# Order of SyncE's tile loads, two staging buffers for masked products, small transfers moved to SyncE, and VectorE's order among the gate rows, in a decoder layer on one core

### What does this kernel compute?

```python
proj = rms_norm(x, ln1_g) @ w_in               # q, k, v | pr (1792 columns) | g_att, g_rwkv
o_att = attend(q, k, v)                        # 3 groups x 4 heads, bands of 128 keys, dilations 1, 4, 16
# RWKV: xs = p + mu * (prev - p); r, k, v, wl, al, gl = split(xs)
def step(S, inp):                              # per token, 8 heads, S is 64 x 64
    sa = einsum('bhij,bhj->bhi', S, na_t)
    S = S * w_t[:, :, None, :] + sa[..., None] * nb_t[:, :, None, :] + v_t[..., None] * k_t[:, :, None, :]
    return S, einsum('bhij,bhj->bhi', S, r_t)
# group norm of y, bonus, gate; then
merged = sigmoid(g_att) * y_att + sigmoid(g_rwkv) * y_rwkv
x = x + merged @ w_o
x = x + conv_ffn(rms_norm(x, ln2_g))           # w_up, a convolution of 3 taps, silu gate, w_down
```

### Which lines change?

1. SyncE's tile loads: the gains become `load_gains(i)`, and stand behind `load_last_products(i)`.
2. `nqs` becomes two buffers, `nqs[k % 2]`, each with its own semaphore. SyncE stores k = 1 to 3 behind the weight load of row 11 + 3c.
3. The sample's small transfers (new rows of the caches, `srow`, `sym`, `wkvs`, the nine stores of the attention) go from ScalarE to SyncE, among the weight loads of rows 21, 24 and 27 and behind the loads of tile 1; `load_blocks` goes from row 22 to row 21. `sym` now stands ahead of `wkvs`.
4. VectorE: `sample_scores` stands ahead of the sample's vectors; `inverted` is cut at 8 and 22 instead of 16, with the first part ahead of the recurrence; the reduction of `sample_attended` becomes a tree of seven sums and an eighth.
5. TensorE and ScalarE: the sample's steps stand at other gate pieces.
6. In the tiles `scores` of unit 1 go ahead of `joined(i, 1)` on both engines.

The diff, with the pure removals of item 3 left out:

```diff
+        nqs1 = mb.put("nqs1", [P, 2, 2, 2, P])
...
-                    for k, row in enumerate((10, 11, 12, 12)):
+                    for k, row in enumerate((10, 11, 11, 11)):
...
-                if n == 22:
+                if n == 21:
                     load_blocks()
+                    sp.wait_ge(sem("z_loaded"), 16 * 51)
+                    for g in range(G):
+                        rows_ = slice(32 * g, 32 * g + 32)
+                        for kv, t in (("k", skn), ("v", svn)):
+                            sp.dma_start(outs[f"{kv}c{g}"][:, (127, 511, 512)[g]].rearrange("b (h j) -> b h j", j=HD),
+                                         t[rows_]).then_inc(sem("z_rows_stored"), 16)
+                if n == 24:
+                    sp.wait_ge(sem("u_act"), U_ACT.index("u_row5") + 1)
+                    for half in range(2):
+                        for q in range(6):
+                            sp.dma_start(srow[half * HD:(half + 1) * HD, q],
+                                         svec[:, q].rearrange("b (h j) -> b h j", j=HD)).then_inc(sem("u_spread"), 16)
+                if n == 27:
+                    sp.wait_ge(sem("u_step"), 9)
+                    for half in range(2):
+                        sp.dma_start(sym[:].rearrange("b (h i) -> b h i", i=HD)[:, :, half * 32:(half + 1) * 32],
+                                     syo[half * HD:(half + 1) * HD]).then_inc(sem("u_ygathered"), 16)
+                    sp.dma_start(outs["wkvs"], sst[:].rearrange("p i j -> p (i j)")).then_inc(sem("wkvs_stored"), 16)
...
+            def load_gains(i):
+                slot, cols = i % 2, slice(i * P, (i + 1) * P)
                 if i >= 2:
                     sp.wait_ge(sem("dve_tail"), step("o_ready", i - 2))
...
             load_last_products(0)
+            load_gains(0)
             load_tile(1)
+            load_gains(1)
+            sp.wait_ge(sem("z_out"), 1)
+            for g in range(G):
+                rows_ = slice(32 * g, 32 * g + 32)
+                sp.dma_start(ao[g, S:T, 0:256].rearrange("b (h j) -> b h j", j=HD), sso[rows_])\
+                    .then_inc(sem("z_stored"), 16)
+                for c in range(2):
+                    sp.dma_start(ao[g, S:T, 256 + 4 * c:260 + 4 * c].unsqueeze(2), snm[rows_, c:c + 1], **slow)\
+                        .then_inc(sem("z_stored"), 16)
             weights(B_RO // 2, B_RO // 2 + 1)
             for i in range(1, NT):
                 if i >= 2:
                     load_tile(i)
                 load_inverse(i)
                 load_last_products(i)
+                if i >= 2:
+                    load_gains(i)
...
                 dve.wait_ge(sem("p_pe"), prep(P_PE, f"f{k}", c))
-                dve.wait_ge(sem("nq_stored"), 16 * (4 * c + k))
+                dve.wait_ge(sem(f"nq_stored{k % 2}"), 16 * (2 * c + k // 2))
...
-                nc.vector.tensor_reduce(sso[:], skc[:].rearrange("p k j -> p j k"), AX.X, ALU.add).then_inc(sem("z_out"), 1)
+                for n in (64, 32, 16, 8, 4, 2, 1):
+                    link(TT_(skc[:, 0:n], skc[:, 0:n], skc[:, n:2 * n], ALU.add))
+                TT_(sso[:], skc[:, 0], skc[:, 128], ALU.add).then_inc(sem("z_out"), 1)
...
                 attend(attended, i, 0)
+                attend(scores, i, 1)
                 joined(i, 1)
                 masked(i, 0)
-                attend(scores, i, 1)
...
             TT_(s4[:, 0], s4[:, 3], s4[:, 3], ALU.mult).then_inc(sem("u_dve"), 1)
+            sample_scores()
             dve.wait_ge(sem("u_act"), U_ACT.index("u_len") + 1)
...
-            sample_scores()
...
+            inverted(0, 8)
             dve.wait_ge(sem("u_spread"), 16 * 12)
...
-            inverted(0, 16)
+            inverted(8, 22)
...
-            inverted(16, BL - 1)
+            inverted(22, BL - 1)
```

TensorE (ScalarE's places move with them by 1 or 2 pieces):

```diff
-            gate_pieces(11, 12)
+            gate_pieces(11, 14)
             pe.wait_ge(sem("u_act"), U_ACT.index("u_sgl") + 1)
...
-            gate_pieces(12, 13)
+            gate_pieces(14, 15)
             pe.wait_ge(sem("u_dve"), U_DVE.index("u_kk_squared") + 1)
...
-            gate_pieces(13, 18)
+            gate_pieces(15, 20)
             pe.wait_ge(sem("u_dve"), U_DVE.index("u_vectors") + 1)
...
-            gate_pieces(18, 23)
+            gate_pieces(20, 25)
...
-            gate_pieces(23, 32)
+            gate_pieces(25, 32)
```

More of the change, by code:

```diff
@@ L267, in program @@
         snm = mb.put("snm", [96, 2])
-        nqs = mb.put("nqs", [P, 2, 2, 2, P])
+        nqs0 = mb.put("nqs0", [P, 2, 2, 2, P])
         assert mb.at <= after_big, mb.at - after_big
+        nqs = nqs0, nqs1
         mb = Map(nc, big)
@@ L463, in store_products @@
                 sp.dma_start(nq_d[2 * k:2 * k + 2, :, 2 * c:2 * c + 2].rearrange("i p h a t -> p i (h a t)"),
[L464 removed]
+                             nqs[k % 2][:].rearrange("p i h a t -> p i (h a t)")).then_inc(sem(f"nq_stored{k % 2}"), 16)
             def load_blocks():
@@ L471, in load_blocks @@
                 sp.wait_ge(sem("p_pe"), prep(P_PE, "f3", 3))
-                sp.wait_ge(sem("nq_stored"), 16 * 16)
+                for n in range(2):
+                    sp.wait_ge(sem(f"nq_stored{n}"), 16 * 8)
                 for h in range(RH):
@@ L502, in load_tile @@
                     sp.dma_start(dst, prep_d[a].rearrange("c p t -> p c t")[:, :, cols]).then_inc(sem(f"t_loaded{slot}"), 16)
+            def load_gains(i):
+                slot, cols = i % 2, slice(i * P, (i + 1) * P)
                 if i >= 2:
                     sp.wait_ge(sem("dve_tail"), step("o_ready", i - 2))
-                for dst, a in ((gain, G1), (plus, G2)):
+                for dst, a in ((tin[slot][4], G1), (tin[slot][5], G2)):
                     sp.dma_start(dst[:], prep_d[a].rearrange("c p t -> p c t")[:, :, cols])                        .then_inc(sem(f"g_loaded{slot}"), 16)
@@ L1022, in _ @@
             nc.scalar.activation(s4[:, 1], ssg[:, 0:4], ACT.Exp, scale=-DECAY).then_inc(sem("u_act"), 1)
[L1023 to L1028, removed]
+            gates(17, 22)
             for q in range(6):
@@ L1031, in _ @@
                 nc.scalar.activation(svec[:, q], bank[2 + q][0:NS, :], ACT.Copy).then_inc(sem("u_act"), 1)
[L1032 to L1037, removed]
+            gates(22, 23)
             act.wait_ge(sem("z_max"), 1)
@@ L1040, in _ @@
             nc.scalar.activation(ssc[:], ssc[:], ACT.Exp, bias=snm[:, 0:1], accum_out=snm[:, 1:2]).then_inc(sem("z_exp"), 1)
[L1041 to L1047, removed]
+            gates(23, 34)
             act.wait_ge(sem("pe_sample"), step("mm_uy", 0))
@@ L1062, in _ @@
             act.wait_ge(sem("z_out"), 1)
[L1063 to L1067, removed]
-                    act.dma_start(ao[g, S:T, 256 + 4 * c:260 + 4 * c].unsqueeze(2), snm[rows_, c:c + 1], **slow)\
-                        .then_inc(sem("z_stored"), 16)
             rwkv(0, before=False)
@@ L1366, in filled @@
                 dve.wait_ge(sem("p_pe"), prep(P_PE, f"f{k}", c))
-                dve.wait_ge(sem("nq_stored"), 16 * (4 * c + k))
+                dve.wait_ge(sem(f"nq_stored{k % 2}"), 16 * (2 * c + k // 2))
                 mask = cst[:, CST["su"][0]:CST["su"][0] + 2 * P].unsqueeze(1).broadcast_to([P, 2, 2 * P])
                 for n, b in enumerate(((6, 7), (4, 5))[k % 2]):
-                    last = TT_(nqs[:, :, n].rearrange("p i a t -> p i (a t)"),
+                    last = TT_(nqs[k % 2][:, :, n].rearrange("p i a t -> p i (a t)"),
                                bank[b][:].rearrange("p (i x) -> p i x", i=2), mask, ALU.mult)
```

14 lines of the change are left out of this document (6 added, 8 removed).

### Where does the old version spend its time?

One profiled execution on the slowest core, in us unless ns is written; L12 is line 12 of the kernel. 1 busy time (PEld: TensorE's weight loads), 2 busy tenths in 40 slices (PEclk: granted clock), 3 DMA queues, 4 the chain that ended last, 5 costly groups with the idle time before them and its releaser, 6 DMA issues.

```text
span 2241.7 us, 31217 instructions
## 1 busy us (share of the span) xinstructions
PE 1954.6 (87%) x12454; PEld 1869.5 (83%) x12454; DVE 1033.1 (46%) x1232; ACT 484.4 (22%) x843; POOL 511.8 (23%) x318
## 2 busy tenths in 40 slices
PE   0899999778888968878788377999999999999998
PEld 0899998667788957877777276999999999999998
DVE  6566106656248935444444367654454545430000
ACT  3233123334021113222223101222222211210000
POOL 1122222111133310000000021333322222243332
PEclk9999999899888978778888698999999999999999
DMA  3122232333365642142222323433333322255321
GB/s 141 48 85 75 70 82 59 121 123 125 141 161 168 180 166 59 51 125 69 66 71 69 127 95 120 151 114 122 113 122 113 120 101 93 76 227 195 95 85 51
DMA packets 170891, 245.18 MB, mean 109 GB/s; under 512 B 59536, under 2 KB 127296, under 8 KB 169792
## 3 DMA queue, kind: packets, MB, share of 16 engines
q1 hardware_dynamic: 111776, 132.89, 19.2%
q10 hardware_dynamic: 59024, 110.99, 14.5%
HBM read 173.52 MB, written 89.13 MB: 117 GB/s over the span
## 4 chain that ended last, share of the span: by engine, by line
PE 80%; DVE 7%; DMA 4%; ACT 3%; ACTq 2%; issue 2%; SPq 2%; POOL 1%; DVEq 0%; POOLq 0%
PE bank L1890 47%; PE bank L2372 11%; PE bank L1938 3%; PE bank L2098 2%; PE bank L2115 2%; PE bank L1958 2%; PE bank L2130 2%; PE bank L2300 1%; DMA nq<-nq 1%; PE bank L2195 1%; PE bank L2147 1%; SPq L516 1%; ACT sc L922 1%; PE bank L2188 1%; PE bank L1908 1%
## 5 line engine op out<-in xcount | busy, mean ns | idle before, releaser
L1890 PE MATMUL bank<-ahi,whi 128*128 128x344 f32 x2064 | 680.8, 330 | 28.5 <-DVE alo L1259 23.9
L1890 PE MATMUL bank<-ahi,wlo 128*128 128x344 f32 x2064 | 663.7, 322 | 0.0
L1890 PE MATMUL bank<-alo,whi 128*128 128x344 f32 x2064 | 663.2, 321 | 0.0
L576 POOL TENSOR_SCALAR whi<-wraw 128x1024 fp32r<-128x1024 f32 x130 | 156.9, 1207 | 1288.4 <-PE bank L1890 909.9
L1890 PEld LDWEIGHTS bank<-ahi,whi 128*128 128x128 f32 x2064 | 392.2, 190 | 44.9 <-DVE alo L1259 24.9
L1890 PEld LDWEIGHTS bank<-alo,whi 128*128 128x128 f32 x2064 | 392.0, 190 | 5.3 <-issue 2.7
L1890 PEld LDWEIGHTS bank<-ahi,wlo 128*128 128x128 f32 x2064 | 391.5, 190 | 0.0
L578 POOL TENSOR_TENSOR wlo<-wraw,whi 128x1024 fp32r<-128x1024 f32 x130 | 321.9, 2476 | 10.8
L1812 DVE TENSOR_TENSOR ug<-bank,nrs 128x344 f32<-128x344 f32 x132 | 67.9, 515 | 231.1 <-PE bank L1890 229.7
L2372 PE MATMUL bank<-hhi,whi 128*128 128x344 f32 x528 | 168.2, 320 | 1.7 <-DVE yst L1869 1.1
L2372 PE MATMUL bank<-hhi,wlo 128*128 128x344 f32 x528 | 168.0, 319 | 0.0
(11 more groups left out here) (314 smaller groups left out, 3003.1 us busy)
## 6 DMA issues: line engine op xcount, KB each, us to landing
wraw<-in_wst SPq DMA_DIRECT2D x136, 512.0 KB, 3.3
hloT<-hlo_st ACTq DMA_DIRECT2D x22, 516.0 KB, 2.7
hlo<-hloT ACTq DMA_DIRECT2D x22, 516.0 KB, 10.1
gT<-stage ACTq DMA_DIRECT2D x16, 516.0 KB, 3.6
stage<-gT ACTq DMA_DIRECT2D x16, 516.0 KB, 3.4
nq<-nqs SPq DMA_DIRECT2D x16, 512.0 KB, 2.9
nq<-nq SPq DMA_DIRECT2D x16, 512.0 KB, 4.8
out_qkT<-stage ACTq DMA_DIRECT2D x12, 516.0 KB, 2.7
```

The costliest lines, as they stand in the source:

```text
L576: nc.gpsimd.tensor_scalar(whi[:, s], wraw[:, s], 1.0, 0.0, ALU.mult, ALU.add).then_inc(sem("w_hi"), 1)
L1890: last = pe.matmul(out[:, 0:PC], wpart[a][:, s, k], by[b][:, k, n * PC:(n + 1) * PC], start=(k == 0 and (a, b) == (0, 0)), stop=(k == KD - ...
```

### How fast was the old version?

| | us |
|---|---|
| median of 3 runs | 2235.87 (2227.66 to 2236.3) |
| profiled execution | 2243.51 |
| its span | 2241.7 |

### What was expected?

The prediction took TensorE's waits for other engines in the middle of the span as the bound. Its terms, 24.5 + 7 + 9.9 + 50.1 + 15 - 3 = 103.5 us, took the 2235.9 median to 2132 us, range 2106 to 2160.

### Faster or slower?

| | before | after |
|---|---|---|
| median of 4 runs, us | 2235.4 | 2142.74 (2140.46 to 2146.37) |
| profiled execution, us (span) | 2243.51 (2241.7) | 2144.39 (2142.6) |
| mean granted clock | 0.929 | 0.950 |
| forecast | | 2132 (2106 to 2160) |

What follows compares the result with a forecast made beforehand.

Steps and rivals of the forecast that it cites:

- gate stretch: Gate rows with the sample's work between them: a shorter serial sample chain gains 7 us, ends -5 and +24.
- The three rounds: Preparation of the RWKV tiles: with two staging buffers VectorE's three waits for the `nqs` store go, 24.5 us.
- Rival D: Preparation: `d3` still meets an unlanded store in three rounds, so 24.5 us stay, 2157 us; chance 0.05.
- The vectors' wait: Gate rows: a new wait of TensorE for the sample's vectors, behind `sample_scores` on VectorE, of 6 to 7 us.
- rival B: Gate rows give nothing or lose, as SyncE's added issues delay weight loads: 7 to 12 us worse, 2139 to 2150; chance 0.17.
- Nine stores: Before the tiles: the sample's stores leave ScalarE, where they preceded the copy TensorE awaits; 9.9 us gained.
- Heads: Start of tiles 2 to 7: TensorE's waits for `nq` and `tb` go once SyncE issues them earlier, 50.1 us.
- the clock behind them: Tiles 2 to 7: without the wait, the first work avoids the lower clock, six times 2.55 us, 15 us gained.
- rival C: Tile starts keep half their wait through colliding loads or lower clock elsewhere: 25 + 8 us worse, 2165; chance 0.06.
- The scores' loss: Tiles: middle unit's scores ahead of `joined` delay `p` by about 0.7 us in four tiles, 3 us lost.
- Rival E: Tiles: denser work is granted only the lower clock, 31 us more in each of seven tiles, 2350 us; chance 0.02.
- Rival A: Gate rows: the sample's chain stays hidden, so they give 24 us instead of 7, 2115 us; chance 0.17.

Runs made afterwards that it cites:

- x_cache: The changed kernel with the second cache load three gate pieces later on ScalarE, so it no longer runs beside the twelve spreads: 2132.47 us.
- u_gains: The changed kernel with the gains' loads put back behind each tile's operands and ahead of the inverse: 2200.86 us.
- u_scores: The changed kernel with the scores of the middle unit put back behind `joined` on TensorE and VectorE: 2137.88 us.
- x_vectors: The changed kernel with VectorE's `sample_scores` put back behind the sample's vectors: 2142.79 us.
- u_tree: The changed kernel with one strided reduction of the sample's sums again in place of the tree of additions: 2143.39 us.

### Why was the prediction right, and by how much it was off?

The time was 2142.7, within the range of 2106 to 2160 and 10.7 us above the forecast of 2132. The mechanisms of the large terms came as forecast; one term, the gate stretch, did not. The sum was 103.5; the span gave 99.1 and the medians 92.7. So 4.4 us of the missing time lie in the sum. The rest is the base: the profiled execution of before lay 8.1 us above its median and that of after 1.6, so one profile's terms were laid without a discount on a median that lay lower.

*The three rounds*, 24.5: came 26.0. The next late thing was VectorE, at 3.3 us a round, as the forecast said (3), and SyncE's longer stay at row 11+3c cost nothing that shows. Rival D is out.

*Gate stretch*, 7: came 1.4. This step failed in one term. The vectors' wait was right (6.2 for 6 to 7), and so was the time of the copies of `svec`: forecast 668 - 26.0 = 642.0, and SyncE's first spread stands at 641.65. From there I took 11.0 us for the spreads "at the same price", with 2.4 us off for the DMA engines that they share with the second cache load. They took 21.1, because the cache load ran into them (`x_cache`). Recurrence (26.0 for 26.7) and gathers (2.6 for 4.5) were 2.6 us quicker than forecast, so TensorE passed there 5 us later than forecast, and a further 1 us went in the gate pieces behind. I had seen that the load lies beside them, and priced it from nothing in particular, where the row of 4.41 us for one small store beside transfers could have served as a warning. The prediction's own sign for rival B, which had 0.17, was a wait for `sym` of over 12 us; it was 15.1, and 2142.7 lies in B's range of 2139 to 2150. In size it stayed short of B: the stretch gave 5.6 us less than forecast, where B had 7 to 12. (B's upper end of 2150 does not follow from its 12 us either; that gives 2144.) The time stayed in the range because this term was small beside the heads. The last group's store of `d1` also ran later than I had it, `d3` at 582.80 instead of 607 - 26.0 = 581. That the same stretch would have *lost* 13.4 us without the new staging, no part of my working had: the terms were not costed apart, and the slow spreads, 10 of the 13 us, stood in neither.

*Nine stores*, 9.9: came 8.6 in the trace, 7.3 when undone. It was taken straight from the earlier trace rows. ScalarE's own loads still stall behind each other: one issue of 5.86 us in the kernel after, 4.82 before, which takes 1 us back.

*Heads*, 50.1, and *the clock behind them*, 15, together 65: undone 58.1, alone 55.3. The wait went whole, and rival C is out. The clock's share was sized as 6 x 2.55 = 15; `u_gains` has 49.2 us of waits and 58.1 of time, so some 9 us of clock: right in kind, too large by 6. The scores' loss was forecast as 3 and is 4.9 by the medians of `u_scores`, 4.1 by its trace. So by the medians the tiles gave 58.1 - 4.9 = 53.2, not the 62.1 of my terms; the profiled pair has 63.0, of which 6.5 may be the surplus of before's profile over its median (8.1) against that of after's (1.6). Some 3 us are not placed. The Trainium skill (*TensorE: Matmul & The Clock Gate*, "HAM oscillation — how this bites in real kernels") has it that a wait for a transfer leaves the next burst at the lower clock. The heads agree: 3.76 us for one group behind a wait, 1.95 without. Rival E is out: the denser tiles were granted 0.86, not less than 0.83.

*Rival A* did not come: the gate stretch did hold more time (TensorE's waits for `sym` and the vectors, 21.3 us), but the chain was not hidden, and one load had to be moved for a part of it.

### What carries over to other kernels?

Look at which waits an in-order issue queue holds ahead of a transfer that somebody needs soon: putting two loads behind their neighbours on SyncE was worth 55 us of the 93, more than the new buffer. When small transfers on the path move to another issuer, look for the large load that leaves another engine in the same microseconds; a profile in which the two don't meet has no price for their meeting. And a small stop that is removed need not give its length: six microseconds taken out ahead of the tiles bought nothing measurable in three of three pairings.

### What did the runs show of the hardware?

- Twelve spreads took 8.05 us to issue, and the last on the chain 2.03 us to land, with the cache load behind them (`x_cache`), and 14.50 and 7.11 us beside that load, which a different engine had issued (the kernel after). A single issue of 6.25 us among issues of 0.6 us marks it.
- A stop of about 2.2 us on TensorE was followed by the full clock in one kernel and by some 10 us at the lower level in another that reached it 6 us sooner (`x_vectors`; one profiled execution of each). The granted clock in 6 us windows shows the place; in the 50 us from 740 it is 0.90 and 0.83.
- A strided sum of 129 x 64 values in 96 partitions on VectorE took 14.93 us as one reduction and 9.97 us as a tree of eight additions; off the path, it changed nothing in the time (`u_tree`).
